# The feed-forward's token sums built by VectorE from the tokens; the attention's values issued beside the transposes

**Profile.** How to read it: one execution, slowest core, us unless ns; L and a number is a source line. 1 busy time by engine, 2 the same in 40 slices (tenths; PEclk the granted TensorE clock), 3 DMA queues, 4 the chain that set the end, 5 groups by cost and what they waited for, 6 DMA issues and landing times.

```text
span 1029.2 us, 13900 instructions
## 1 busy us (share of the span) xinstructions
PE 1020.4 (99%) x4780; PEld 836.5 (81%) x4780; DVE 764.0 (74%) x906; ACT 527.6 (51%) x943; POOL 503.1 (49%) x353
## 2 busy tenths in 40 slices
PE   9999999999999999999999999999999999999997
PEld 7877788777888788888888888888888888888897
DVE  7988768888798787787777777876776665754658
ACT  7567855554777534334434355443455453653334
POOL 0000071333315797887887557445557555741221
PEclk9999999999999999999999999999999999999998
DMA  9111102101003667767767698667975664600004
GB/s 347 43 32 51 41 1 93 41 21 62 1 1 138 237 240 264 275 241 264 278 243 259 241 345 329 199 208 269 334 259 176 192 199 151 218 1 1 1 1 164
DMA packets 63980, 166.28 MB, mean 162 GB/s; under 512 B 6960, under 2 KB 9008, under 8 KB 61872
## 3 DMA queue, kind: packets, MB, share of 16 engines
q1 hardware_dynamic: 63088, 164.43, 45.8%
q10 hardware_dynamic: 832, 1.05, 0.3%
HBM read 115.12 MB, written 50.33 MB: 161 GB/s over the span
## 4 chain that ended last, share of the span: by engine, by line
PE 91%; DVE 6%; ACT 2%; issue 2%; DVEq 0%; POOL 0%; ACTq 0%; POOLq 0%
PE bank L821 29%; PE bank L822 29%; PE bank L823 29%; PE bank L936 1%; DVE h_lo L1998 1%; PE bank L907 1%; DVE r_ffn L1710 1%; PE bank L951 1%; PE bank L966 0%; PE bank L974 0%; DVE acc L468 0%; ACT t_hi L1485 0%; DVE r_mix L1710 0%; DVE qT L1938 0%; ACT prob L1334 0%
## 5 line engine op out<-in xcount | busy, mean ns | idle before, releaser
L821 PE MATMUL bank<-h_hi,w_hi 128*128 128x512 f32 (+1 forms) x574 | 220.4, 384 | 0.1
L822 PE MATMUL bank<-h_lo,w_hi 128*128 128x512 f32 (+1 forms) x574 | 217.0, 378 | 0.0
L823 PE MATMUL bank<-h_hi,w_lo 128*128 128x512 f32 (+1 forms) x574 | 216.9, 378 | 0.0
L779 POOL TENSOR_TENSOR left_lo<-left_raw,left_hi 128x512 fp32r<-128x512 f32 x88 | 125.0, 1428 | 105.7 <-ACT left_hi L1542 105.5
L2171 DVE TENSOR_TENSOR right_lo<-right_raw,right_hi 128x512 fp32r<-128x512 f32 x88 | 119.4, 1371 | 56.9 <-ACT right_hi L1543 56.4
L821 PE MATMUL bank<-right_hi,left_hi 128*128 128x512 f32 x352 | 136.9, 389 | 0.0
L823 PE MATMUL bank<-right_hi,left_lo 128*128 128x512 f32 x352 | 136.9, 389 | 0.0
L822 PE MATMUL bank<-right_lo,left_hi 128*128 128x512 f32 x352 | 136.9, 389 | 0.0
L821 PEld LDWEIGHTS bank<-h_hi,w_hi 128*128 128x128 f32 x574 | 108.0, 188 | 27.9 <-issue 6.3
L823 PEld LDWEIGHTS bank<-h_hi,w_lo 128*128 128x128 f32 x574 | 108.0, 188 | 20.5
L822 PEld LDWEIGHTS bank<-h_lo,w_hi 128*128 128x128 f32 x574 | 108.1, 188 | 19.3 <-issue 0.2
(11 more groups left out here) (254 smaller groups left out, 2037.1 us busy)
## 6 DMA issues: line engine op xcount, KB each, us to landing
w_raw<-in_w_ff SPq DMA_DIRECT2D x28, 512.0 KB, 5.6
right_raw<-u_b SPq DMA_DIRECT2D x56, 256.0 KB, 4.4
w_set<-in_w_ff SPq DMA_DIRECT2D x26, 512.0 KB, 5.7
w_sums<-w_set SPq DMA_DIRECT2D x13, 1024.0 KB, 3.9
left_raw<-w_sums SPq DMA_DIRECT2D x48, 256.0 KB, 4.0
left_raw<-in_w_ff SPq DMA_DIRECT2D x40, 256.0 KB, 3.0
u_b<-u SPq DMA_DIRECT2D x16, 512.0 KB, 3.0
u_t<-usq SPq DMA_DIRECT2D x16, 512.0 KB, 6.6
```

Of the source, the lines that this page charges most:

```text
L779: pool.tensor_tensor(left_lo[o][:, :], left_raw[o][:, :], left_hi[o][:, :], ALU.subtract).then_inc(left_ready, 1)
L821: pe.matmul(o, whi, hh, start=first, stop=False, skip_group_check=onto)
L822: pe.matmul(o, whi, hl, start=False, stop=False, skip_group_check=onto)
L823: return pe.matmul(o, wlo, hh, start=False, stop=last, skip_group_check=onto)
```

**Timings so far.**

- time, median of 3 runs (lowest to highest): 1032.23 us (1031.74 to 1034.08)
- the profiled execution's own time, and its span: 1031.02 us, 1029.2 us
- PE (TensorE matmul): 1020.4 us busy, 99%, 4780 matmuls
- DVE (VectorE): 764.0 us, 74%, 906 instructions
- ACT (ScalarE): 527.6 us, 51%, 943
- POOL (GpSimd): 503.1 us, 49%, 353
- chain that ended last, by engine: PE 91%, DVE 6%, ACT 2%, issue 2%

**Task.**

```python
h = rmsnorm(x, g_mix); z = h @ w_in                   # RG-LRU columns, q, k, v
...
out = einsum(probs, v)                                # chunks of 64, window 128
y_att = rmsnorm(out, g_attn_out)
x = x + concatenate([y_lru, y_att]) @ w_out
h = rmsnorm(x, g_ffn)                                 # x * rsqrt(mean(x*x)+eps) * g_ffn
x = x + square(relu(h @ w_ff1)) @ w_ff2               # 1024 -> 4096 -> 1024
gate = sigmoid(rmsnorm(x, g_ple) @ w_ple_gate)
x = x + gate * (p @ w_ple_proj)
out = rmsnorm(x, g_final)
```

**Change tried.** VectorE makes each sum in one two-step operation, (token tile x norm weight) plus or minus the other operand, so that of 16 scaled copies by ScalarE four remain (`x_scale`, the quarter n12); `minus_ffn` holds the negated weight for T1. The sums T3 come before an inversion instead of after it, and the sums T2 and T4 alternate with the low parts of T1 and T2. The plain blocks use other PSUM banks, which changes the waits of the second block and of the first four products. ScalarE's order changes with them: high parts of T1 first, the copy of 1/rms into PSUM later. In the attention, the values of unit u-1 are issued next to the transposes of unit u, behind the first of its two L groups, where they stood alone behind the second group of unit u-1; the last unit's values stay alone and use bank 4, and VectorE reads the values after the softmax sum.

```diff
...
 IN_BANKS = 4
 OUT_BANKS = 3
 A_BANKS = (1, 2, 0, 3)
-FIRST_FF = ((1, 2, 0, 3), (4, 5, 1, 2))
+FIRST_FF = ((1, 2, 4, 5), (1, 2, 4, 5))
 GATE_AT = [7, 10, 13, 16]
...
         probT = at("probT", G + 8 * KB, [P, 1024])
         bias = at("bias", G + 12 * KB, [P, 512])
         r_ffn = at("r_ffn", ST + 3 * 4 * HP, [P, SEQ])
-        raw = ((at("raw00", G, [P, LT, HALF]), at("raw01", T, [P, LT, HALF])),
-               (at("raw10", T + 8 * KB, [P, LT, HALF]), at("raw11", Q, [P, LT, HALF])))
+        x_scale = at("x_scale", G, [P, LT, HALF])
         usq = at("usq", KV + 4 * (PAD + SEQ), [P, 2, HALF])
         u22 = at("u22", Y + 12 * KB, [P, 2, HALF])
...
                 3: h_hi[:, 0:LT, 0:HALF], 4: at("t4_hi", Q + 8 * KB, [P, LT, HALF], F32R)}
         t_lo = {1: at("t1_lo", G, [P, LT, HALF], F32R), 2: at("t2_lo", T + 8 * KB, [P, LT, HALF], F32R),
                 3: h_lo[:, 0:LT, 0:HALF], 4: at("t4_lo", Q, [P, LT, HALF], F32R)}
-        t_raw = {1: raw[0][0], 2: raw[1][0], 3: at("t3_raw", Y, [P, LT, HALF]), 4: raw[1][1]}
+        t_raw = {1: x_scale, 2: at("t2_raw", T + 8 * KB, [P, LT, HALF]), 3: at("t3_raw", Y, [P, LT, HALF]),
+                 4: at("t4_raw", Q, [P, LT, HALF])}
         late = at("late", KV, [P, 2, HALF])
         sq3 = at("sq3", KV, [P, RING, HALF])
...
         (v_mix, v_conv, v_bconv, v_ba, v_bi, v_lam, v_lru, v_att, v_ffn, v_ple, v_fin, sink) = (
             vec[:, VEC[n]] for n in VEC)
         c_tanh, c_exp = lam[:, 4, :], lam[:, 5, :]
+        minus_ffn = lam[:, 0, :]
         bank = [ctx.enter_context(nc.psum_tensor(f"bank{i}", [P, HALF], F32)) for i in range(8)]
...
         def v_win(c):
             return (v_first, v_second)[c // 8], c % 8
+
+        def value_bank(u):
+
+            return bank[4 if u == UNITS - 1 else 3]
         def by_chunk(ap):
             return ap.rearrange("p (c q) -> p c q", q=CHUNK)
...
                 pe.wait_ge(pt0_read, u + 1)
                 pe.wait_ge(pt1_read, u + 1)
-                if u >= 1:
+                if u == UNITS - 1:
+                    pe.wait_ge(rms_done, SS_ATT + 1)
+                elif u >= 1:
                     pe.wait_ge(o_read, u)
                 else:
                     pe.wait_ge(main_free, L0)
                 for cp in range(2):
                     v, c = v_win(2 * u + cp)
                     for g in range(NKV):
-                        last = pe.matmul(bank[3][g * HD:(g + 1) * HD, cp * 256:(cp + 1) * 256],
+                        last = pe.matmul(value_bank(u)[g * HD:(g + 1) * HD, cp * 256:(cp + 1) * 256],
                                          v[:, c, g * HD:(g + 1) * HD],
                                          probT[:, g * 512 + cp * 256:g * 512 + (cp + 1) * 256],
                                          start=True, stop=True)
...
                     group(L0 + g, IN_PIECES + n, LT, m, hf, 0, H_LRU + 4 * hf if n == 0 and m == 0 else None,
                           g % 8 == 0)
                     if i == 0:
+                        if u >= 1:
+                            values(u - 1)
                         turn_p(u)
                         if u + 2 < UNITS:
                             scores(u + 2)
-                values(u)
+            values(UNITS - 1)
             for g in range(A_GROUPS):
                 hf, n, m = g // 8, (g % 8) // 4, g % 4
                 if g == 3:
-                    pe.wait_ge(o_read, UNITS)
+                    pe.wait_ge(o_read, UNITS - 1)
                 group(A0 + g, IN_PIECES + 2 + n, LT, m, hf, LT, H_ATT + 4 * hf if n == 0 and m == 0 else None,
                       hf == 0 and m == 0)
                 if g == 2:
...
             for b in range(PLAIN):
                 pe.wait_ge(w_split, 2 * (FF_FIRST + b + 1))
                 for hf in range(2):
-                    if b == 0:
-                        pe.wait_ge(main_free, A0 + (14, 16)[hf])
-                    elif hf == 1:
-                        pe.wait_ge(u_scaled, 2)
+                    if b == 0 and hf == 0:
+                        pe.wait_ge(main_free, A0 + 14)
+                    elif b == 1:
+                        pe.wait_ge(u_scaled, (2, 4)[hf])
                     for k, m in [(k, m) for k in range(KD) for m in range(2)]:
                         if b == 0 and m == 0:
                             pe.wait_ge(ffn_ready, KD * hf + k + 1)
...
                         if b == 0 and hf == 1 and m == 1 and k == 1:
                             sum_rows(SS_FFN + 1, acc, 7)
             for i in range(PRODUCTS):
-                if i < 4:
-                    pe.wait_ge(u_scaled, (3, 7, 4, 8)[i])
+                if i in (1, 3):
+                    pe.wait_ge(u_scaled, 6 if i == 1 else 5)
                 if i < 4:
                     pe.wait_ge(t_ready[(2, 2, 1, 3)[i]], LT)
                 if i == 6:
...
             def ffn_scale(k, hf):
                 act.wait_ge(main_free, A0 + 8 * hf + k + 1)
-                if hf == 1 and k >= LT:
-                    act.wait_ge(h_ready, H_PLE)
-                act.activation(raw_h(k, hf), xT[:, k, half(hf)], ACT.Copy, scale=v_ffn[:, k:k + 1]
+                act.activation(x_scale[:, k, :], xT[:, k, half(hf)], ACT.Copy, scale=v_ffn[:, k:k + 1]
                                ).then_inc(ffn_scaled, 1)
             def ffn_square(k, hf):
...
                     ffn_split(k, 0)
             for k in range(KD):
                 ffn_square(k, 1)
-                ffn_scale(k, 0)
                 if k < LT:
+                    ffn_scale(k, 0)
                     ffn_split(LT + k, 0)
                 else:
                     ffn_split(k - LT, 1)
...
             high(2 * FF_FIRST + 2)
             high(2 * FF_FIRST + 3)
             root(SS_FFN + 1, 7, r_ffn, D)
-            for k in range(KD):
-                ffn_scale(k, 1)
             def first_part(b):
                 act.wait_ge(u_scaled, 4 * b + 1)
...
                     act.wait_ge(t_made[i], k + 1)
                     if i == 3 and k == 0:
                         act.wait_ge(ff1_done, 6)
-                    if i == 2:
-                        act.wait_ge(ffn_ready, KD + k + 1)
                     act.activation(t_hi[i][:, k, :], t_raw[i][:, k, :], ACT.Copy).then_inc(t_high[i], 1)
                     if i > 2:
                         continue
                     n = LT * (i - 1) + k
                     if n < 2:
-                        act.wait_ge(u_scaled, 3 + n)
+                        act.wait_ge(main_free, A0 + 16)
                     else:
                         act.wait_ge(t_ready[1 + (n - 2) // LT], (n - 2) % LT + 1)
                     act.wait_ge(t_high[i], k + 1)
...
                 act.activation(left_hi[o][:, :], left_raw[o][:, :], ACT.Copy).then_inc(left_high, 1)
                 act.activation(right_hi[o][:, :], right_raw[o][:, :], ACT.Copy).then_inc(right_high, 1)
+            t_high_part(1, (0, 1))
             square_b11((0, 0, 1))
-            t_high_part(1, (0, 1))
+            t_high_part(1, (2, 3))
             act.wait_ge(ff1_done, 4)
             act.wait_ge(w_split, 2 * (FF_FIRST + 2))
             w1_high_part((2, 0, 1), 0, 32, 0)
-            square_b21((0, 0, 1))
-            t_high_part(1, (2, 3))
             t_high_part(2)
             for i in range(1, 5):
                 w1_high_part((2, 0, 1), 0, 32, i)
+            square_b21((0, 0, 1))
             first_part(1)
             t_high_part(3)
-            for hf in range(2):
-                act.activation(bank[4 + hf][:, :], r_ffn[:, half(hf)], ACT.Copy).then_inc(r_banked, 1)
             t_high_part(4)
             act.wait_ge(t_ready[3], LT)
             for i in range(5, PRODUCTS):
                 w1_high_part((2, 0, 1), 0, 32, i)
+            act.wait_ge(u_scaled, 8)
+            for hf in range(2):
+                act.activation(bank[4 + hf][:, :], r_ffn[:, half(hf)], ACT.Copy).then_inc(r_banked, 1)
             first_bank((2, 0, 1))
             square_b11((1, 0, 1))
             square_b21((1, 0, 1))
...
                 dve.wait_ge(o_done, u + 1)
                 dve.tensor_copy(qT[:, 2 * u:2 * u + 2, :, :],
-                                bank[3][:, :].rearrange("p (c j q) -> p c j q", c=2, q=CHUNK)).then_inc(o_read, 1)
+                                value_bank(u)[:, :].rearrange("p (c j q) -> p c j q", c=2, q=CHUNK)).then_inc(o_read, 1)
             def add_l(g):
                 n, hf, m = g // 8, (g % 8) // 4, g % 4
...
             softmax_sum(1)
             for u in range(UNITS - 1):
                 if u >= 1:
+                    softmax_sum(u + 1)
                     read_o(u - 1)
-                if u >= 1:
-                    softmax_sum(u + 1)
                 add_l(2 * u)
                 dve.wait_ge(pt_done, 2 * u + 2)
                 if u >= 1:
...
             att_low(1)
             for g in range(3, 9):
                 add_a(g)
+            link(dve.tensor_scalar(minus_ffn, v_ffn[:, 0:LT], -1.0, None, ALU.mult))
             for k in range(KD - 1):
```

(37 more changed lines are left out.)

**Outcome.** New time over old: 1.0031, so close to no change.

The changed kernel takes 1035.39 us (median of 10 runs, 1033.67 to 1037.67) against 1032.34 us for the kernel before (10 runs, 1031.15 to 1034.08): a ratio of 1.0031, 95% interval 1.0023 to 1.0039. It is 0.3% slower, 3.05 us by the medians; the prediction was 1030.2 us.

A forecast was written before the change was run, and what follows sets the result against it. TensorE was taken to bound the kernel from the attention to the end; 0.7 + 0.4 + 0.9 = 2.0 us saved gave 1030.2 us, range 1028.6 to 1032.8 (faster 0.47, same 0.42, slower 0.11).

The forecast's parts named there:

- the chain "starts two or three microseconds sooner": Slot preparation ending in `late`: with banked copies and low parts earlier, it starts sooner and TensorE's 0.9 us goes.
- The strongest way to slower, 1036 us: Two-SBUF-operand sums stretch beside GpSimd and the values' later read delays the attention norm: some 4 us net; slower 0.11.
- The values, 0.7 us: Attention: joining transposes saves 0.20 us per switch, at most 1.4 us; half kept, as the later read may delay the norm.
- The second product, 0.4 us: Feed-forward, at 335.27 us: other banks remove a late-bank wait of 0.28 plus 0.11 us, 0.4 together.
- The fourth block, 0.9 us: Feed-forward, at 352.67 us: TensorE's 0.79 us wait for `late`, plus 0.11 of restart, goes.

**Why the prediction was wrong.**

The prediction was 1030.2 us, 2.0 us faster: 0.7 from the attention's values, 0.4 from a wait at the feed-forward's second product and 0.9 from a wait at its fourth block. Measured: 1035.39 us against 1032.34, a ratio of 1.0031 (1.0023 to 1.0039), 3.05 us slower.

**The main cause.** VectorE comes late to one operation, the first hidden sum of the feed-forward's third block (it adds one product to another). The sum starts at 346.08 us instead of 341.54 (0.35 us of it an offset that the two executions have from their start), and TensorE meets this twice. Behind the sum VectorE frees the bank that TensorE needs for the fifth product: in the kernel before that bank was free at 343.0, half a microsecond before TensorE came for it at 343.56; lateness of 4.2 us gives the new wait of 3.5 us. And the first product of the fourth block needs a bank that comes free at the end of a chain through VectorE, ScalarE and GpSimd, which by the waits in the trace begins at this sum. In the kernel before it started 11.13 us behind the sum, after a wait of 0.79 us: there was no slack there. In the seven of the ten other kernels in which TensorE waited there, it started 11.10 to 11.12 us behind the sum. So lateness at the sum passes whole to the fourth block.

With T4's low parts, the work just ahead of this sum, cut to 16 columns (that low part left out of the product), the sum started at 343.34, TensorE waited 0.3 us at the fifth product, and the kernel took 1033.26 us, 1.3 over the kernel before in place of 3.05. Over all runs the lost time is within 0.8 us of the sum's lateness, except for the whole change (4.5 us later and 3.05 lost, but the start is read from an execution that took 1037.17 us). Each start below holds an offset of 0.1 to 0.7 us from the execution's start-up against the kernel before.

| what was changed | first hidden sum starts, us | time over the kernel before, us |
|---|---|---|
| nothing | 341.54 | 0 |
| the attention part alone | 342.30 | 0.65 |
| the change, load first, block sums early | 343.33 | 2.2 |
| the change, T4's low parts cut | 343.34 | 1.3 |
| the change, weight load ahead of the store | 343.36 | 2.2 |
| the kernel before, T3's block sum late | 343.86 | 1.9 |
| the change, T3's block sum back | 344.45 | 2.5 |
| the new operations, old order | 344.93 | 2.9 |
| the change, fourth product of the third block twice | 345.84 | 3.5 |
| the whole change | 346.08 | 3.05 |
| the new operations, old order but T3's token sums ahead of the inversion | 351.94 | 10.2 |

**The failed step: the chain "starts two or three microseconds sooner".** The prediction let the chain of slot preparation, which ends in the fourth block's bank, start sooner because ScalarE's copies into banks and the low parts would come earlier, and took the 0.9 us wait there as gone. Instead the last low parts, T4's, started at 340.39 instead of 336.94 us, the first hidden sum came 4.5 us later, and `late`, the end of the chain, at 356.42 instead of 351.93, 4.5 us later too. The prediction looked at what the change moves forward, not at what then stands behind it, in three in-order queues:
- VectorE: the sums of T1, T2 and T4 over the first plain block's hidden values (block sums) stand behind sixteen alternating operations, and the second block's relus come at 333.79 and 334.82 instead of 328.50 and 329.10.
- SyncE: T3's block sum was moved behind T1's token sums and two relus. Its store stands in the queue ahead of the third block's weight load, so the load went out at 316.98 instead of 310.70. With the load alone put ahead of the store the kernel took 1034.32 us, 2.2 over the one before: this path is worth about 1 us of the 3.05, not sharply, since the intervals overlap. Moving that one sum in the kernel before cost 1.9 us, with TensorE's longest wait at another product.
- ScalarE: the high parts stand behind the split of that late weight, and VectorE waited 3.24 us for one.

**The strongest way to slower, 1036 us, came nearest.** It said that sums with two SBUF operands would stretch beside GpSimd, and that the values' later read would delay the attention's norm; both happened, and the prediction gave them too little weight. It looked for the stretch in the wrong place, though: of the eight sums and eight low parts in a row only two sums stretched, to 1.19 us. T3's four token sums took 4.87 us where the plain ones had taken 2.50; one of them took 2.88, beside a GpSimd operation of 2.83. T4's low parts took 5.76 instead of 4.68.

The stretch is also largely why no reordering gave the time back. With the old order the token sums ran unstretched (2.74 per four), but T4's low parts started 1.5 us later than in the kernel before, slid into GpSimd's next operations and took 6.56 us, so that the hidden sum behind them was 3.4 us late; the kernel took 1034.84 us. With the block sums moved early as well as the load, the relus came 1.6 us sooner than with the load alone, and the low parts took 5.78 instead of 4.67; 1034.28 us. With the old order and T3's token sums ahead of the inversion, twelve of the sixteen token sums took 15.4 instead of 8.2 us; 1042.21 us. Being late by one microsecond can cost more than one, when the work then falls beside GpSimd.

The Trainium skill, page "SBUF — State Buffer", section "Who interferes with whom", says that a VectorE operation with two SBUF inputs and a GpSimd operation that reads SBUF exclude each other, while a VectorE operation with at most one SBUF input, outside its two-port modes, doesn't contend. The trace agrees in kind: with GpSimd at work, low parts with their high part in PSUM stayed at 0.68 us, while those with both inputs in SBUF took up to 1.79.

```profile
L2081 DVE SCALAR_TENSOR_TENSOR t_raw<-xT,vec,x_scale x8: 739/744/2880, 303.9 to 320.3; 128x512 f32<-128x512 f32 x8
L2092 DVE TENSOR_TENSOR t_lo<-t_raw,bank x4: 675/678/686, 325.5 to 330.2; 128x512 fp32r<-128x512 f32 x4
L2092 DVE TENSOR_TENSOR t_lo<-t_raw,t_hi x4: 678/1760/1792, 340.4 to 344.4; 128x512 fp32r<-128x512 f32 x4
```

These are views of single source lines in the changed kernel: durations in ns as least, median and greatest, then first and last start. The same line L2092 shows both cases, with PSUM (`bank`) and with SBUF (`t_hi`) as second operand.

**The values, 0.7 us: half right.** Joining them to the transposes and scores did shorten TensorE's work: 0.57 us over some five units, 0.11 per unit where the prediction had 0.20. But with the values issued and read later the attention's norm came later (inversion at 235.99 instead of 235.17), and TensorE waited 1.06 and 0.24 us for it, where the kernel before shows no such wait. The prediction named this risk and took half off; it took all. The attention part alone gave a ratio of 1.0008 (0.9999 to 1.0018): no gain, perhaps 0.65 us of loss. How much of the delay is the later issue and how much the later read, no run separates.

**The second product, 0.4 us: right.** The product starts 0.23 us after its predecessor instead of 0.51, and the matmul lasts 0.39 instead of 0.50. But it could not show in the time by itself: TensorE came to the fourth block early already and waited. **The fourth block, 0.9 us: wrong.** The wait is missing in the profiled execution because TensorE itself starts that block 5.9 us later; with the load moved forward it is back with 1.1 us, and so it is with the fourth product computed twice.

**What stays open.** The parts don't add up to an exact split between order and operations: the old order with the new operations gave neither the old time nor that of a pure stretch. The 1.3 us left with T4's low parts cut are not split either. The half clock behind TensorE's 3.5 us wait took about 2.7 us in the profiled execution (13 matmuls at 0.43 instead of 0.23 us); since TensorE would have waited at the fourth block otherwise, it delayed that block by 1.4 us, 12.5 us behind the hidden sum instead of 11.1. With the fourth product computed twice the clock stayed at full, and the kernel still took 1035.63 us, so the half clock is not what sets the median. It seems to touch some executions only: the granted clock over the whole execution was 0.994 in three of the ten, the profiled one among them (1036.51 to 1037.67 us), and 0.995 to 0.998 in the others (median 1034.87).

**What to carry to other kernels.**

Before moving work of an in-order engine, list what then stands behind it in every queue, a store's semaphore in the DMA queue included, and compare the lateness with the slack at each place where the bounding engine takes something from it, read from when a bank is freed and when TensorE comes for it: here 0.5 us at the fifth product, and none at the fourth block, where TensorE waited already. Work taken off an engine with time to spare and put as operations with two SBUF operands on VectorE is priced by what GpSimd does beside it, not by its length alone; the same twelve sums took 8.2 or 15.4 us. A gain of 0.1 us per unit on TensorE is soon eaten if the result that the next stage waits for is read later.

**What the runs showed of the hardware.**

GpSimd stretches as well. In the run with the new operations in the old order, two additions of the same shape on GpSimd, the first beside VectorE's sums:

```profile
317.71 3.50 POOL L756 TENSOR_TENSOR s_raw<-w_raw 128x512 f32<-128x512 f32 x1 [11.13 <-DMA w_raw<-in_w_ff]
321.29 1.30 POOL L758 TENSOR_TENSOR w_raw<-w_raw 128x512 f32<-128x512 f32 x1
```

3.50 us against 1.30: there VectorE's sums kept their 0.68 to 0.74 us and GpSimd paid, where elsewhere VectorE paid. In this case the engine that had begun first kept its time: VectorE's last four token sums began at 317.33, ahead of GpSimd's addition. With T3's token sums ahead of the inversion GpSimd's addition began first, at 316.53 against 316.71, and took 1.29 us, while VectorE's four sums took 5.73 instead of 2.73.

Half clock did not follow from a wait's length alone. After TensorE's wait of 3.5 us in the changed kernel the granted clock was 0.50. After one of 1.9 us (T3's block sum back) it was 0.57 on the mean of the four us behind it, and after one of 2.2 us (the kernel before, that sum late) also 0.57. But it did not fall after one of 2.2 us with the new operations in the old order, nor after one of 3.5 us with T3's token sums ahead of the inversion (1.00 from 353.4 to 357.4).
